# First half-FFN of the first prompt tile from x times the gains, with the token's norm factor applied behind the products

### What does this kernel compute?

```python
def rmsnorm(x, g):
    xf = x.astype(jnp.float32)
    y = xf * lax.rsqrt(jnp.mean(xf * xf, axis=-1, keepdims=True) + EPS)
    return (y * g.astype(jnp.float32)).astype(x.dtype)

def swiglu_ffn(x, w_in, w_out):
    g, u = jnp.split(x @ w_in, 2, axis=-1)
    return (jax.nn.silu(g) * u) @ w_out
...
def reference(x_prompt, x_sample, ...):
    def run(x, pos0, s0_all, k_buf, v_buf):
        ...
        for layer in range(DEPTH):          # 2 layers
            x = x + 0.5 * swiglu_ffn(rmsnorm(x, norm_gains[layer, 0]), ffn_w_in[layer, 0], ffn_w_out[layer, 0])
            h = rmsnorm(x, norm_gains[layer, 1])
            if layer < N_A_LAYERS:          # layer 0: gated linear attention
                y, s_fin = gla_mixer(h, ..., s0_all[layer])
            else:                           # layer 1: 12 query heads, groups (window, dilation) = (128,1), (512,4), (2048,16)
                q = (h @ attn_w_q[bl]).reshape(b, n, N_Q_HEADS, HEAD_DIM)
                q = rope(rmsnorm(q, q_norm[bl]), pos).reshape(b, n, N_GROUPS, HEADS_PER_GROUP, HEAD_DIM)
                y = dilated_window_attention(q, k_src, v_src, n_pad) @ attn_w_out[bl]
            x = x + y
            x = x + 0.5 * swiglu_ffn(rmsnorm(x, norm_gains[layer, 2]), ffn_w_in[layer, 1], ffn_w_out[layer, 1])
            if layer == N_A_LAYERS - 1:
                k_new, v_new = shared_kv(x, kv_norm, kv_w, k_norm, pos)
        ...
    run(x_prompt, 0, zero state, no cache); run(x_sample, PAST_LEN, state_gla, cached keys and values)
```

### What was edited?

Tile 0's first norm is split. ScalarE and VectorE write x times the gains into h as the pieces of x land (even blocks on ScalarE, odd ones on VectorE), and the squares into blocks of the FFN's activation buffer. The thread that sums the squares and makes the factor per token runs beside the FFN. Behind the products, each block's gate and up products are multiplied by the factor on VectorE (post0). One filler run of 120 products replaces three of 72, 12 and 36. The first weight unit has no wait left except that the transfers of x were issued, the next two wait for the pieces of x that the first two waited for; tile 1's pieces of x and first weight units, the constants CB, and WG2, WLR move two to six weight units later; the constants CF move ahead of x; GpSimd's memsets move ahead. In the first FFN the sample tile takes each unit singly, with the weights as the stationary operand. In the attention of layer 1, the queries of the dilated groups are written in order of their residue, so that the score products read 128 (or 32) neighbouring columns in place of every 4th or 16th.

```diff
@@ -495,9 +495,9 @@
     NWS = 8
 
 
-    first = {(0, "fi0", 0): [("x", "b0", 3)], (0, "fi0", 1): [("x", "b0", 7)]}
+    first = {(0, "fi0", 1): [("x", "b0", 3)], (0, "fi0", 2): [("x", "b0", 7)]}
     for k in range(4):
-        first[(1, "fi0", k)] = [units[(0, "fi0", 12 + 2 * k)].key]
+        first[(1, "fi0", k)] = [units[(0, "fi0", (14, 16, 18, 20)[k])].key]
     for t in (2, 3):
         for k in range(1, 6):
             first[(t, "fi0", k)] = [("x", "b%d" % (t % 2), 7)]
@@ -666,9 +666,9 @@
             if T.t == 0:
                 qe = (SP, ACT)[q % 2]
             if T.n == 32:
-                yield need(lambda: "CF" in S.lastw)
+                yield need(lambda: ("x", "b0", 7) in S.lastw)
             if T.t == 1:
-                after = units[(0, "fi0", 3 + 2 * q)]
+                after = units[(0, "fi0", (5, 7, 9, 11)[q])]
                 yield need(lambda: after.ready)
             w = len(ms) * T.n
             src = xp[T.t] if T.n == 512 else xs
@@ -685,16 +685,33 @@
                 yield need(lambda: "norm0" in done)
             yield from squares(range(8))
         else:
+            T.rs0 = None
+
+            def products(z):
+                for half in range(2):
+                    ms = (4 * half + z, 4 * half + z + 2)
+                    for m in ms:
+                        if z:
+                            yield O(DVE, (lambda e, m=m: e.tensor_scalar(out=T.h[:, m, :], in0=T.x[:, m, :], scalar1=G[:, m:m + 1], scalar2=None, op0=ALU.mult)),
+                                    [xk(T, m), "CF"], [hk(T, m)], c_dve(512))
+                        else:
+                            yield act(T.h[:, m, :], T.x[:, m, :], AF.Copy, 512, [xk(T, m), "CF"], [hk(T, m)], scale=G[:, m:m + 1])
+                        done.add(("h", T.nm, 1, m))
+                    for m in ms:
+                        sq, k = T.act[:, 13 + m, :], rk(T, ("act", 13 + m))
+                        if z:
+                            yield stt(sq, T.x[:, m, :], 1.0 / 1024, T.x[:, m, :], ALU.mult, ALU.mult, 512, [xk(T, m)], [k])
+                        else:
+                            yield act(sq, T.x[:, m, :], AF.Square, 512, [xk(T, m)], [k], scale=1.0 / 32)
+                        done.add(("sq", T.nm, 0, m))
+
             for z in range(2):
-                TH.spawn(squares(range(z, 8, 2)), -1, T.rank)
+                TH.spawn(products(z), -1, T.rank)
 
     def square(T, m):
 
         sqn = T.sqn
-        if T.t == 0 and sqn == 0 and m % 2:
-            yield stt(T.h[:, m, :], T.x[:, m, :], 1.0 / 1024, T.x[:, m, :], ALU.mult, ALU.mult, T.n, [xk(T, m)], [hk(T, m)])
-        else:
-            yield act(T.h[:, m, :], T.x[:, m, :], AF.Square, T.n, [xk(T, m)], [hk(T, m)], scale=1.0 / 32)
+        yield act(T.h[:, m, :], T.x[:, m, :], AF.Square, T.n, [xk(T, m)], [hk(T, m)], scale=1.0 / 32)
         if T.n == 512 and (T.t or sqn):
             k = T.nsq
             T.nsq = (k + 1) % 8
@@ -718,23 +735,17 @@
         n = T.n
         sqn = T.sqn
         if T.t == 0 and sqn == 0:
-            b, bw = yield from get_banks(2)
-
-            def busy(k, cost):
-                def fn(e):
-                    ins = None
-                    for _ in range(k):
-                        ins = e.matmul(PS[bw][:, 0:128], lhsT=ones, rhs=ones, start=True, stop=True)
-                    return ins
-                return O(PE, fn, ["ONE"], [("ps", bw)], cost)
-            yield busy(72, 5.0)
+            (b,) = yield from get_banks(1)
+
+            def busy(e):
+                ins = None
+                for _ in range(120):
+                    ins = e.matmul(PS[b][:, 0:128], lhsT=ones, rhs=ones, start=True, stop=True)
+                return ins
+            yield O(PE, busy, ["ONE"], [("ps", b)], 8.5)
             for m in range(8):
                 yield need(lambda: ("sq", T.nm, sqn, m) in done)
-                yield mm(PS[b], [(ones, T.h[:, m, :])], [hk(T, m), "ONE"], b, n, start=(m == 0), stop=(m == 7))
-                if m == 3:
-                    yield busy(12, 0.5)
-            yield busy(36, 1.5)
-            put(bw)
+                yield mm(PS[b], [(ones, T.act[:, 13 + m, :])], [rk(T, ("act", 13 + m)), "ONE"], b, n, start=(m == 0), stop=(m == 7))
         else:
             yield need(lambda: all(("sq", T.nm, sqn, m) in done for m in range(8)))
             (b,) = yield from get_banks(1)
@@ -748,6 +759,8 @@
         yield act(rs, rs, AF.Exp, n, [k], [k], scale=-0.5)
         T.sqn += 1
         done.add("norm%d" % T.t)
+        if T.t == 0 and sqn == 0:
+            T.rs0 = i
         return i
 
     def norm_apply(T, gcol, i, free=True):
@@ -840,7 +853,25 @@
             put(*bs)
             done.add(("act", T.nm, f, j))
 
-        if n == 32:
+        def post0(j, bs, g, u):
+            i, c = yield from T.pool.get("ffn", 2, 6)
+            buf, k, sg, ks = T.pool.aps[i], T.pool.key(i), T.pool.aps[c], T.pool.key(c)
+            pk = [("ps", b) for b in bs]
+            yield need(lambda: T.rs0 is not None)
+            rs, kr = T.pool.aps[T.rs0], T.pool.key(T.rs0)
+            yield tt(buf, g, rs, ALU.mult, n, [pk[0], kr], [k])
+            yield act(sg, buf, AF.Exp, n, [k], [ks], scale=-1.0)
+            yield act(sg, sg, AF.Ln, n, [ks], [ks], bias=1.0)
+            yield act(sg, sg, AF.Exp, n, [ks], [ks], scale=-1.0)
+            yield tt(sg, sg, buf, ALU.mult, n, [ks, k], [ks])
+            yield tt(buf, u, rs, ALU.mult, n, [pk[1], kr], [k])
+            put(*bs)
+            yield tt(T.act[:, j, :], sg, buf, ALU.mult, n, [ks, k], [rk(T, ("act", j))])
+            T.pool.put("ffn", i, c)
+            done.add(("act", T.nm, f, j))
+
+        four = n == 32 and f > 0
+        if four:
             hn = T.hn
             for j in range(0, NF - 1, 4):
                 us = []
@@ -861,7 +892,7 @@
                     u.left -= 1
                 TH.spawn(post4(j, b), -3, T.rank)
 
-        for j in (range(NF) if n == 512 else [NF - 1]):
+        for j in ([NF - 1] if four else range(NF)):
             u = yield from use(T, "fi%d" % f, j)
             v = u.ap.rearrange("p (kt c) -> p kt c", kt=8)
             if n == 512:
@@ -878,7 +909,7 @@
                 yield mm(g, [(v[:, kt, 0:128], T.h[:, kt, :]) for kt in range(8)], hks(T) + [u.key], bs[0], n)
                 yield mm(up, [(v[:, kt, 128:256], T.h[:, kt, :]) for kt in range(8)], hks(T) + [u.key], bs[-1], n)
             u.left -= 1
-            TH.spawn(post(j, bs, g, up), -3, T.rank)
+            TH.spawn((post if T.t or f else post0)(j, bs, g, up), -3, T.rank)
         yield need(lambda: all(("act", T.nm, f, j) in done for j in range(14)))
 
         def evac(m, b):
@@ -1414,7 +1445,12 @@
 
         def qpost(c, b):
             def write(t1, rs, k1, k2):
-                yield tt(T.QT[:, c, :], t1, rs, ALU.mult, n, [k1, k2], [rk(T, ("qt", c))])
+                d = (1, 4, 16)[c // 2]
+                if n == 512 and d > 1:
+                    by = lambda ap: ap.rearrange("p (i r) -> p r i", r=d)
+                    yield tt(T.QT[:, c, :].rearrange("p (r i) -> p r i", r=d), by(t1), by(rs), ALU.mult, n, [k1, k2], [rk(T, ("qt", c))])
+                else:
+                    yield tt(T.QT[:, c, :], t1, rs, ALU.mult, n, [k1, k2], [rk(T, ("qt", c))])
                 done.add(("q", T.nm, c))
             yield from norm_rope(T, b, 63, tab, 6, write)
             left[0] -= 1
@@ -1464,6 +1500,7 @@
             pk = pk2(T, slot)
             nb = len(kbs)
             w = nb * 256
+            qs = qsl.start * 128 if g else qsl.start
             bs = yield from get_banks(2)
 
             def fs(e):
@@ -1473,7 +1510,7 @@
                         for hp in range(2):
                             ins = e.matmul(PS[bs[hp]][:, bi * 256 + jj * 128:bi * 256 + jj * 128 + 128],
                                            lhsT=KT[hp * 64:hp * 64 + 64, jj, sl_(k0, 128, kst)],
-                                           rhs=T.QT[hp * 64:hp * 64 + 64, 2 * g + jj, qsl], start=True, stop=True)
+                                           rhs=T.QT[hp * 64:hp * 64 + 64, 2 * g + jj, qs:qs + 128], start=True, stop=True)
                 return ins
             keys = []
             for kb in kbs:
@@ -1535,7 +1572,7 @@
                         for hp in range(2):
                             ins = e.matmul(PS[bs[hp]][0:np_, rr * 64 + jj * 32:rr * 64 + jj * 32 + 32],
                                            lhsT=KT[hp * 64:hp * 64 + 64, jj, sl_(r, np_, 16)],
-                                           rhs=T.QT[hp * 64:hp * 64 + 64, 4 + jj, sl_(r, 32, 16)], start=True, stop=True)
+                                           rhs=T.QT[hp * 64:hp * 64 + 64, 4 + jj, 32 * r:32 * r + 32], start=True, stop=True)
                 return ins
             yield O(PE, fs, [("KT", z, a) for z in range(np_ // 32) for a in range(2)] + [rk(T, ("qt", 4 + a)) for a in range(2)],
                     [("ps", b) for b in bs], 16 * 0.045, shape=ROWS)
@@ -1679,8 +1716,14 @@
```

(17 more changed lines are left out.)

### Where does the old version spend its time?

How to read it: one execution, slowest core, us unless ns; L and a number is a source line. 1 busy time by engine, 2 the same in 40 slices (tenths; PEclk the granted TensorE clock), 3 DMA queues, 4 the chain that set the end, 5 groups by cost and what they waited for, 6 DMA issues and landing times.

```text
span 2310.9 us, 40248 instructions; the slowest of 8 cores (2296.3 to 2310.9 us)
## 1 busy us (share of the span) xinstructions
PE 2258.3 (98%) x13626; PEld 1083.7 (47%) x13879; DVE 1209.3 (52%) x2094; ACT 1141.2 (49%) x2131; POOL 319.6 (14%) x599
## 2 busy tenths in 40 slices
PE   8899999999999999999999999999999999999998
PEld 4444544544444444445444445445444444444444
DVE  4435664566435476357532545645663356735642
ACT  4534745654543465444652256456455336644551
POOL 2111111111111111110111111111111111011010
PEclk9999999999999999999999999999999999999999
DMA  9997898878988999897999898988999999598793
GB/s 184 155 173 148 153 171 140 136 129 156 163 151 138 179 157 172 148 155 149 165 170 184 152 171 153 149 142 146 161 164 164 160 162 167 100 168 144 143 169 90
DMA packets 101464, 357.08 MB, mean 155 GB/s; under 512 B 12400, under 2 KB 17552, under 8 KB 101136
## 3 DMA queue, kind: packets, MB, share of 16 engines
q0 software_dynamic: 84144, 326.25, 85.1%
q1 hardware_dynamic: 16832, 27.21, 3.9%
q10 hardware_dynamic: 288, 1.05, 0.2%
HBM read 663.17 MB, written 15.40 MB: 294 GB/s over the span
## 4 chain that ended last, share of the span: by engine, by line
PE 93%; DMA 3%; issue 2%; DVE 1%; ACT 1%; POOL 0%; ACTq 0%; DVEq 0%; POOLq 0%
PE pst L634 88%; DMA ring<-wfo 2%; DMA ring<-wfi 1%; PE pst L857 1%; PE pst L1474 0%; ACT pb L639 0%; DMA x<-xp 0%; DVE h L650 0%; PE pst L1496 0%; PE pst L1536 0%; ACT h L639 0%; PE pst L1110 0%; PE pst L1109 0%; PE pst L1092 0%; PE pst L1500 0%
## 5 line engine op out<-in xcount | busy, mean ns | idle before, releaser
L634 PE MATMUL pst<-h,ring 128*128 128x512 bf16 x5990 | 1360.7, 380 | 23.3 <-DMA ring<-wfi 5.3
L634 PEld LDWEIGHTS pst<-h,ring 128*128 128x128 bf16 x6144 | 591.8, 98 | 724.6 <-issue 40.5
L634 PE MATMUL pst<-r,ring 128*128 128x512 bf16 x3057 | 698.4, 380 | 6.5 <-issue 2.0
L639 ACT ACTIVATE pb<-pb 128x512 f32<-128x512 f32 x856 | 534.5, 630 | 74.0 <-DVE pb L941 13.8
L639 ACT ACTIVATE pb<-pst 128x512 f32<-128x512 f32 (+1 forms) x472 | 278.2, 596 | 493.9 <-PE pst L634 476.0
L647 DVE TENSOR_TENSOR pb<-pb,pst 128x512 f32<-128x512 f32 x368 | 251.6, 686 | 475.0 <-ACT pb L639 472.7
L634 PEld LDWEIGHTS pst<-r,ring 128*128 128x128 bf16 x3136 | 302.5, 98 | 358.4 <-issue 5.7
L530 POOL DMA_DIRECT2D ring<-wfi x336 | 177.7, 531 | 1052.5 <-PE pst L634 842.5
L639 ACT ACTIVATE h<-x 128x512 bf16<-128x512 f32 x188 | 116.8, 627 | 362.7 <-DVE x L650 272.6
L647 DVE TENSOR_TENSOR r<-pb,pst 128x512 bf16<-128x512 f32 x336 | 230.2, 687 | 47.1 <-DVE pb L647 40.8
L650 DVE SCALAR_TENSOR_TENSOR x<-pst,x 128x512 f32<-128x512 f32 x128 | 88.2, 689 | 192.5 <-PE pst L634 187.9
(11 more groups left out here) (161 smaller groups left out, 1018.7 us busy)
## 6 DMA issues: line engine op xcount, KB each, us to landing
ring<-wfi POOLq DMA_DIRECT2D x336, 512.0 KB, 9.9
ring<-wfo POOLq DMA_DIRECT2D x128, 672.0 KB, 8.5
ring<-wgl POOLq DMA_DIRECT2D x64, 512.0 KB, 10.3
y_p<-x SPq DMA_DIRECT2D x32, 256.0 KB, 6.8
x<-xp SPq DMA_DIRECT2D x14, 512.0 KB, 7.7
ring<-wqd POOLq DMA_DIRECT2D x12, 512.0 KB, 12.5
ring<-wod POOLq DMA_DIRECT2D x16, 384.0 KB, 9.6
ring<-wkv POOLq DMA_DIRECT2D x8, 512.0 KB, 7.9
```

The costliest lines, as they stand in the source:

```text
L634: ins = e.matmul(out, lhsT=l, rhs=r, start=(start and i == 0), stop=(stop and i == last), skip_group_check=skip)
L639: return O(ACT, lambda e: e.activation(out=out, in_=in_, func=func, scale=scale, bias=bias), reads, writes, c_act(n))
```

### What were the times without the change?

| what | value |
|---|---|
| time, median of 3 runs | 2312.45 us (2312.34 to 2314.77) |
| profiled execution, its own time | 2312.45 us |
| its span, slowest core | 2310.9 us (cores 2296.3 to 2310.9) |
| TensorE (PE) busy | 2258.3 us, 98% |
| VectorE (DVE) busy | 1209.3 us, 52% |
| ScalarE (ACT) busy | 1141.2 us, 49% |
| GpSimd (POOL) busy | 319.6 us, 14% |
| chain that ended last | PE 93%, DMA 3%, issue 2%, DVE 1%, ACT 1% |
| mean granted TensorE clock of the slowest core | 0.995 |
| PE busy by stretch (us) | 15 to 20: 2.98 of 5; 20 to 40: 19.90 of 20; 40 to 60: 17.90 of 20; 60 to 80: 14.46 of 20; 80 to 100: 19.53 of 20 |
| share of the DMA engines by stretch | 0 to 5: 0.48; 5 to 60: 1.00 to 1.04; 60 to 80: 0.83; 80 to 100: 1.00 |

### What was predicted before the run?

It took 3 to 66 us to be bound by what transfers bring in, and in which order. Start 5, clock 1.5, singles minus 2, stride 0.5 summed to 5 us won: 2307.5 us, range 2301 to 2314.

### Faster or slower?

New time over old: 1.0021, so close to no change.

The changed kernel took 2319.07 us at the median of 12 runs, beside 2313.61 us for the kernel before on the same chip: ratio 1.0021, 95% interval 1.0012 to 1.0030. It is slower by about 5 us. The medians hold runs that another state of the chip disturbed; the ratio is of undisturbed runs alone.

What follows compares the result with a forecast made beforehand.

Steps and rivals of the forecast that it cites:

- The term that carried the sum: Start, up to the 65 us weight wait: 5 us won, 1.5 us less slow clock, 2 us lost to singles.
- Products from about 13 us, 4 us earlier: Kernel start: first real product at about 13 us, not 17.29, with the first weight unit landing with x.
- TensorE past the wait at about 60 us, 5 us won, and 1.5 us of slow clock: The 5.29 us weight wait ending at 65.26: passed at about 60 us, 5 us won, 1.5 us slow clock besides.
- The singles cost 6 us, 2 of them left: First FFN's sample products: twenty singles at 0.6 us, about 6 us more, over half hidden in weight waits, leaving 2.
- The stride costs little, 0 to 1 us: Attention score products of 128 columns, 236 at 59 ns each: 0 to 1 us won from neighbouring columns.
- The rival of the prediction: First FFN: VectorE holds PSUM banks, TensorE waits 0.5 us per block, singles cost 6 us: about 2318 us; slower 0.17.

Runs made afterwards that it cites:

- The start alone: The changed kernel with queries stored as before and the samples' units in fours again, leaving split norm and transfer order: ratio 1.0015 to the kernel before.
- the singles alone: The kernel before with only the sample tile's units of the first FFN taken singly: ratio 1.0014 to the kernel before.
- the residue part alone: The kernel before with only the dilated groups' queries stored by residue: ratio 0.9991 to the kernel before.

### Why was the prediction wrong?

**The term that carried the sum, 5 us and 1.5 us won at the start less 2 for the singles, came out as 1.9 us lost by 110 us, mainly because the first weight unit took transfers from x; and two pauses that no term held cost 3.7 us at 279 us and 3.2 us at 861 us.** Elsewhere 3.3 us were won back, where the sum had 0.5; together that is the 5 us lost. The largest single effect that runs isolate, about 4 us, is the pause at 861 us; its cause comes first.

**The singles (the sample tile's 16 products for each weight unit, in place of groups of four units) lengthen TensorE's stream of instructions, and a border between two of its blocks falls into the shortest products of the kernel.** TensorE's instructions come in packets of 16 KB, 256 instructions, over the same transfer engines that carry the weights: there are as many such packets as borders, 115 before and 117 after. Over the whole kernel a block lasts 20 us on average (2310.9 us, 115 packets), and at most borders no pause is seen: over ten variants of the kernel, 90 pauses of over 0.6 us stand within a group of products with no wait in the middle, all of them at a record of TensorE whose number leaves the same remainder by 256, and each ends a block used up in 3 to 10 us. In tile 0's attention most products have 32 columns or fewer: TensorE ran from one border at 859.77 us to the next at 863.4 in 3.6 us, and then stood for 2.87 us until the next block had come. The change puts 21 groups of 16 products in place of five of 32, one of 16 and five transposes, 155 products more; by the records that is 294 instructions more ahead of this attention (310 products and weight loads, less 16 semaphore instructions), which moves the borders there by 38 of 256. Two kernels that differ from the changed one only in a number of filler products at the very start, 850 us earlier, show what that costs. With 248 in place of 120, which leaves the borders where the change put them, the kernel took 1.0012 of the time before (1.0003 to 1.0022) and every core had a pause of 3.4 to 5.4 us at that place; with 92, which moves them by 56 instructions, it took 0.9994 (0.9984 to 1.0003), with a pause above 1.6 us in two cores of eight: 4 us less on the same chip. With 220 it took 0.9990, on another chip. The changed kernel took 1.0021. So with the borders elsewhere the change is as fast as the kernel before or a little faster, and still not by the 5 us of the forecast. Nothing in the prediction spoke of this, and the profile of the kernel before did hold a sign of it, a group of sample products broken in the middle by 2.00 us of "issue":

```profile
857.46 0.32 PE L1656 MATMUL pst<-rsb,ring 128*64 128x8 bf16 x10
859.77 0.87 PE L1656 MATMUL pst<-rsb,ring 128*64 128x2 bf16 x42 [2.00 <-issue]
```

The Trainium skill, in "Runtime: NRT & Kernel Launch", section "Instruction fetch mechanics", says that the instruction memory is refilled in 16 KiB blocks of 256 instructions, over a transfer queue of the sequencer's own, and that the cost of a border is "mostly hidden". The size of the block agrees with those 90 pauses at one remainder of 256; that the cost is hidden does not hold in this kernel's stretches of short products, where single pauses of up to 5.4 us were measured.

**"Products from about 13 us, 4 us earlier": they came 5 us later.** The prediction let the first weight unit share the transfers with x and charged the later units for it, not x. But x was what the first product needed: in the changed kernel its second half was read at 18.6 us (11.16 before), and the first product started at 22.24 us (17.29 before). With the first unit held back until the second of x's four pieces had landed, the second until the last, and nothing else changed in the order, the first product came at 15.1 to 18.3 us and the kernel took 1.0008 of the time before, about 3 us less than the changed kernel. With these waits known to the scheduler, so that it laid out the start anew, the kernel was 2.8 us ahead of the kernel before by 110 us: the direction of the forecast, once x comes first. The trace of the changed kernel's first 18 us has 1.06 MB of weights moved beside 2.1 MB of x. Nor did the chain leave the front altogether: the sums of the squares stayed ahead of the first product in TensorE's order, so that from the last read of x to the first product it still took 3.6 us (18.60 to 22.24), where the whole chain had taken 6.1 (11.16 to 17.29).

The Trainium skill, in "DMA: Bandwidth & Descriptors", section "Queues, rings and completion order", says that each transfer engine takes turns between the queues that have work, packet by packet. By that rule a unit issued beside x takes its turns at once, and the trace agrees: x is complete only when those 1.06 MB of weights are there as well.

**"TensorE past the wait at about 60 us, 5 us won, and 1.5 us of slow clock": the direction held, the gain did not.** The wait of 5.29 us for a weight unit was gone, TensorE was busy for 40.00 of 40 us from 40 to 80 us. But it had begun 5 us later, so the wait had only moved to the front, and the low clock moved with it: a granted clock of 0.5 (1.2 GHz) stood at 15 to 25 us, after TensorE's idle time from 9.7 to 15.9 us, in place of 65 to 68 us, after the wait of 5.29 us. By 110 us the kernel was 1.9 us behind. With the first two units held back behind x, 3.8 us of waits for weights came back between 35 and 53 us in one core, less in the others: that the stretch is bound by what is brought in was right, and the sum should have let it take back part of an earlier start.

**"The singles cost 6 us, 2 of them left": about right by themselves, by luck.** A single takes 0.40 us of TensorE, not 0.6 (its 16 products start at 47.28 us and the next products at 47.68); the busy time per product read from the profile was too long a pace, so the cost is under 3 us and not 6. Alone in the kernel before, the singles cost 2.4 us by 110 us, and then 4.5 us around 861 us at the moved border, which the prediction had not.

**"The stride costs little, 0 to 1 us": it cost TensorE more.** The score products of 128 columns fell from 14.0 to 10.8 us. In time the store of the queries by residue alone made 0.9991 of the time before (0.9981 to 1.0000), about 2 us, which is not clear of the forecast. The mean of 59 ns was of strided and plain products together; at 46 ns all plain, the strided ones, nearly half (112 of 236 by the kernel's loops), must have taken about 74, an estimate.

**What it left out besides the borders** is a pause of 2.9 us in every core at 279 us, where TensorE waits for VectorE's FFN work, after VectorE had stood for 5.04 us in front of a product of the attention that TensorE's order puts behind 24 FFN products and a single; that stretch takes 3.7 us more than before. The start alone, the singles alone and the residue part alone do not have it, so it comes with the order that the scheduler lays out for more than one of them together. Which, and whether another order would lose it, stays open. The rival of the prediction, PSUM banks held by VectorE's longer chain at each of the 21 blocks, did not happen: no wait of TensorE between 30 and 95 us. Its time, about 2318 us, was nearly met, by other causes; and its own terms (10.5 us of waits and 6 for the singles, against 7 won) add up to about 2322 us.

### What carries over to other kernels?

When a change adds or removes instructions on an engine, the later borders of its instruction blocks move, and where the kernel has a stretch of very short instructions (here with the transfer engines at a share of 1.0), that alone can be worth microseconds; a few idle instructions more or fewer at the start tell it from the change itself. A pause that the profile calls "issue" in the middle of a group that has one wait is the sign. And a first transfer put beside the one that everything waits for delays that one: at the start, count what the first product needs, not what the engines could also be carrying.

### What did the runs show of the hardware that was not expected?

- TensorE paused at borders of 256 instructions where the block before had been used up fast, in 3 to 10 us (median block 20): 0.6 to 5.4 us each, at record numbers with one remainder (all 90 within groups), in all ten kernels; the instruction queue had one packet of 16 KB for each border.
- 100 filler products more at the start of a kernel made it about 7 us faster (ratios 0.9990 and 1.0021, on two chips); of 5.6 us in the traces 3.7 lie 850 us later, at the moved borders, and 0.8 at the start.
- Products that read every 4th column took about 74 ns where neighbouring columns took 46 (an estimate, worked out from 14.0 and 10.8 us for 236 products, 112 of them strided).
